# Order of a row maximum and a cached key slot on VectorE, in attention tiles of one piece

**Profiler page.** The page is one execution under the profiler, slowest core; times in us unless marked ns, Lnnn a source line. Parts: engine busy times, 40 slices in busy tenths (PEclk is TensorE's granted clock), DMA queues, the critical chain, the costliest instruction groups (busy, mean ns, idle before and its releaser), DMA issues.

```text
span 1996.1 us, 31645 instructions
## 1 busy us (share of the span) xinstructions
PE 1874.6 (94%) x9659; PEld 1163.2 (58%) x9659; DVE 1500.9 (75%) x3141; ACT 633.5 (32%) x1508; POOL 232.8 (12%) x420
## 2 busy tenths in 40 slices
PE   7999999999999999996888999999999999999997
PEld 4444455544445455554566667667666677766662
DVE  3588877767877787686757787788878888878753
ACT  2333333334444445453433312211222122212211
POOL 1000122211111111111151000000000000000031
PEclk9899999989999999998989999999999999999998
DMA  7354566644445443465448565546655555466473
GB/s 248 116 179 152 176 217 205 195 158 158 141 155 164 139 150 131 151 217 187 156 127 290 179 197 180 180 158 199 206 186 198 180 192 191 162 223 208 163 250 122
DMA packets 177566, 358.65 MB, mean 180 GB/s; under 512 B 21312, under 2 KB 38448, under 8 KB 177408
## 3 DMA queue, kind: packets, MB, share of 16 engines
q1 hardware_dynamic: 142464, 239.13, 36.8%
q0 software_dynamic: 34944, 117.58, 17.7%
HBM read 324.55 MB, written 32.08 MB: 179 GB/s over the span
## 4 chain that ended last, share of the span: by engine, by line
PE 73%; DVE 14%; ACT 5%; DMA 4%; issue 3%; SPq 2%; POOL 0%; DVEq 0%; ACTq 0%; POOLq 0%
PE PT L480 17%; PE PS L809 16%; PE PS L914 11%; PE PS L540 5%; PE PD L598 4%; PE PO L564 4%; DVE sc L1539 3%; DVE Kt L1534 3%; PE PT L549 3%; PE PS L976 2%; DMA Kt<-in_cache_k_dram 2%; ACT Pr L1145 2%; PE PS L737 1%; DVE negm L1555 1%; SPq L2226 1%
## 5 line engine op out<-in xcount | busy, mean ns | idle before, releaser
L480 PE MATMUL PT<-W,xT 128*128 128x512 f32 x960 | 434.5, 601 | 1.3 <-ACT xT L1108 1.3
L1534 DVE TENSOR_TENSOR Kt<-Kt,qb 128x1024 f32<-128x1024 f32 x256 | 312.0, 1219 | 55.7 <-DMA Kt<-in_cache_k_dram 54.5
L1539 DVE TENSOR_REDUCE sc<-Kt 128x16 f32<-128x1024 f32 x256 | 312.1, 1219 | 8.0
L809 PE MATMUL PS<-W,normw 128*128 128x256 f32 x1024 | 306.5, 381 | 0.0
L480 PEld LDWEIGHTS PT<-W,xT 128*128 128x128 f32 x960 | 178.5, 194 | 193.5 <-issue 191.4
L914 PE MATMUL PS<-region 128*128 128x512 f32 x512 | 233.7, 599 | 6.0 <-ACT region L1407 5.2
L809 PEld LDWEIGHTS PS<-W,normw 128*128 128x128 f32 x1024 | 195.9, 191 | 27.1
L1145 ACT ACTIVATE Pr<-PS,negm 128x512 f32<-128x512 f32 (+7 forms) x192 | 165.3, 864 | 124.1 <-DVE negm L1553 103.7
L809 PE MATMUL PS<-W,xbuf 128*128 128x256 f32 x512 | 155.9, 386 | 0.4 <-ACT region L1354 0.4
L540 PE MATMUL PS<-region,Q 64*128 64x512 f32 (+3 forms) x640 | 147.1, 570 | 9.0 <-ACT Pr L1145 9.0
L914 PEld LDWEIGHTS PS<-region 128*128 128x128 f32 x512 | 93.0, 192 | 104.0 <-issue 96.6
(11 more groups left out here) (388 smaller groups left out, 2413.7 us busy)
## 6 DMA issues: line engine op xcount, KB each, us to landing
Kt<-in_cache_k_dram SPq DMA_DIRECT2D x512, 256.0 KB, 2.9
Vt<-in_cache_v_dram POOLq DMA_DIRECT2D x192, 256.0 KB, 3.8
Vt<-in_cache_v_dram SPq DMA_DIRECT2D x136, 256.0 KB, 3.8
PTs<-in_cache_v_dram SPq DMA_DIRECT2D x68, 256.0 KB, 3.0
Pr<-in_cache_v_dram SPq DMA_DIRECT2D x34, 256.0 KB, 3.8
gw<-in_cache_v_dram SPq DMA_DIRECT2D x34, 256.0 KB, 4.3
W<-in_w_in_dram SPq DMA_DIRECT2D x4, 2048.0 KB, 19.2
xT_scratch<-xT POOLq DMA_DIRECT2D x16, 512.0 KB, 4.2
```

The source lines that it names most:

```text
L480: mm = pe.matmul(Pj, xT[:, c, :], W[:, b, c, :], start=(c == 0), stop=(c == DC - 1))
L809: mm = pe.matmul(PS[:, BANK[b], a], rowsx, W[:, b, c, a], start=(c == 0 and a.start == 0), stop=(c == DC - 1), skip_group_check=True)
L1534: link(ve.tensor_tensor(kp, kp, qb[:, :].unsqueeze(1).to_broadcast([P, 2, G]), ALU.mult))
L1539: ve.tensor_reduce(sc[:, g % 2, bass.ds(r16, 2), :].rearrange("p a c -> p (a c)"), kp.rearrange("p a (c d) -> p (a c) d", d=64), X, ALU.ad ...
```

**Timings so far.**

| | before |
|---|---|
| median of 3 runs | 2000.84 us (1998.18 to 2002.92) |
| profiled execution | 1997.75 us |
| its span | 1996.1 us |
| TensorE matmul busy | 1874.6 us (94%) |
| VectorE busy | 1500.9 us (75%) |
| ScalarE busy | 633.5 us (32%) |
| chain that ended last, by engine | PE 73%, DVE 14%, ACT 5%, DMA 4% |

**Computes.**

```python
def diff_attention(q, k, v, q_pos, k_pos, lam):
    ...
        s = jnp.einsum('bqhcd,bkhcd->bhcqk', qi.astype(F32), kf) * scale
        mask = k_pos[None, :] <= pi[:, None]
        p = jax.nn.softmax(jnp.where(mask, s, -jnp.inf), axis=-1)
        a = p[:, :, 0] - lam * p[:, :, 1]
        return jnp.einsum('bhqk,bkhv->bqhv', a, vf)
...
    k_past = cache_k[l][page_table].reshape(n_seq, n_pages * PAGE_SIZE, N_ATT_HEADS, 2 * ATT_HEAD_DIM)
    v_past = cache_v[l][page_table].reshape(n_seq, n_pages * PAGE_SIZE, N_ATT_HEADS, 2 * ATT_HEAD_DIM)
```

**Modification.** In one-piece tiles, for heads 0 to 2, VectorE's second key slot of the head is called behind the next head's row maximum (and, in head 2, behind `chain_x`), and no longer in front of it. Head 3 had this order already. Two-piece tiles are as before.

```diff
@@ -1802,12 +1802,12 @@
                             if opens:
                                 a_weights(g)
                             gate_a(t + 1)
-                        else:
-                            key_slot(t, s + 1, g)
                     if h == 2 and t + 2 < NT:
                         chain_x(t + 2)
                     if after_h:
                         row_max(*after_h)
+                    if not two and h < 3:
+                        key_slot(t, s + 1, g)
                     if h == 0 and t:
                         norm_a(t - 1)
                     if h == 3:
```

**Estimate beforehand.** The prediction took TensorE to bound the one-piece tiles, busy for 39.87 of 40 us. Six passages from head 0 to head 1 at 1.75 us add 10.5 us, for a forecast of 2011 us, range 2005 to 2015.

**After the run.** Run time went up by 0.74%.

The kernel with the change took 2012.08 us (median of 4 runs, 2005.47 to 2016.88), the kernel before in the same comparison 1999.51 us (1995.93 to 2002.92). The ratio is 1.0074, with a 95% interval of 1.004 to 1.0107: slower, by 8 to 21 us of 1999.5.

A forecast was written before the change was run, and what follows sets the result against it.

The forecast's parts named there:

- The mechanism: One-piece tiles: the moved slot stands between scores and next join, which gates TensorE; six passages lose 1.75 us each.
- In front of the row maximum the slot is free, since VectorE waits there for scores.: Before the next head's row maximum: the slot costs nothing, as VectorE still waits 2.54 us for scores in tile 6.
- the few tenths that were foreseen: Tile 2, head 0 to 1: the row maximum gains a few tenths of a us, taken off the stall.
- The price is the slot of 2.45 us less the slack of the join of head 1: Head 0 to 1: slack 0.83 us in tile 6, 0.15 in tile 2; stalls 1.6 and about 1.9 us.
- Tiles 1, 2, 3, 5, 6 and 7 pay, tiles 0 and 4 don't.: Six tiles lose 10.5 us; tile 0 has no normalization, tile 4 keeps its first key slot behind the join.
- From head 1 on the slot fits, by about 1 us.: One-piece tiles, from head 1 on: the moved slot should fit, with about 1 us to spare.
- TensorE has no later wait that gives the time back.: TensorE after the six passages: no later wait to give back the 10.5 us.
- The strongest way to no loss: shorter waits in tiles 0 and 4.: Tiles 0 and 4: earlier exponentials and denser key slots offset the six losses, ending at 2001 us; within 0.2% 0.11.

**Why the prediction was right.**

The forecast was 2011 us, 2005 to 2015, slower. It measured 2012.08 us, 12.6 us over the kernel before, ratio 1.0074 (1.004 to 1.0107). The mechanism was right. That the number is only 1 us off is partly luck: the forecast added 10.5 us, in the profiled execution the one-piece tiles lost 15.1 us, and the four runs lie between 2005.47 and 2016.88 us.

The main cause, shown: the change puts a key slot of 2.45 us between the scores of head 1 and its join, where the 3.4 us of normalization and another slot already stand, and TensorE, which bounds these tiles, waits for that join in six of them: 1.97, 2.21, 2.39, 1.60, 1.67 and 1.68 us. With the slot moved in head 0 alone all six waits were there, the one-piece tiles lost 12.8 of the 15.1 us, and the kernel took 2005.89 us against 1998.97. With the slot moved in heads 1 and 2 alone the six were gone, but for 0.45 and 0.19 us in tiles 1 and 2, and it took 1997.19 us. With all slots moved but the normalization put ahead of the row maximum they were gone too, and it took 1998.26 us.

Point by point:

- *In front of the row maximum the slot is free, since VectorE waits there for scores.* Right where it was read: in tile 6 that wait grew from 2.54 to 4.93 us, by one slot, and the row maximum came no sooner after the scores. In tiles 1 to 3 VectorE did not wait there before the change; the slot ended after the scores, and without it the row maximum of head 1 came 0.25 to 0.41 us sooner behind them, the few tenths that were foreseen.
- *The price is the slot of 2.45 us less the slack of the join of head 1, that is the time for which the join is ready before TensorE turns it.* Right, and close: for tile 6 a stall of 1.6 us was read from the trace before (2.45 less 0.83), 1.67 came; for tile 2 1.9, and 2.21 came.
- *Tiles 1, 2, 3, 5, 6 and 7 pay, tiles 0 and 4 don't.* Right: six new waits in just these tiles, and in tile 4 the old one of 0.71 us, unchanged. The sum was put at 10.5 us; the waits add up to 11.5, about 11.1 net of the 0.39 us that tile 3 waited before. That tile had no slack to take off.
- *From head 1 on the slot fits, by about 1 us.* Right for the joins: none of heads 2 and 3 made TensorE wait after the change, though the room is small: with the normalization put first the joins of head 2 in tiles 1 and 4 came 0.28 and 0.77 us late. The moved slots of heads 1 and 2 also delay the scaling of the next x, which the estimate left out; with all slots moved that cost about 0.7 us in tiles 2 and 3, and with head 0's slot alone nothing.
- *TensorE has no later wait that gives the time back.* Right: TensorE stays late by the full sum, 15.1 us, from tile 0's first products to the last turning of tile 7.
- What the sum lacked: a wait of TensorE can cost more than its length. Behind the waits of tiles 2 and 3 the granted clock fell to half, and the matmuls behind each took 1.6 us longer in all, 3.2 us in the profiled execution. With the slot moved in head 0 alone it happened behind one of the two. The Trainium skill's page "TensorE: Matmul & The Clock Gate", Part 1, says that a clock gate follows how busy the engine has been recently, and gives 1.2 and 2.4 GHz as its two states; the trace agrees, with 0.51 to 0.55 of full clock over stretches that were 1.00 before.
- *The strongest way to no loss: shorter waits in tiles 0 and 4.* It did not come: tile 4's wait is 0.71 us in both kernels, and in tile 0 TensorE's rows keep their distances to 0.01 us. VectorE's waits for key transfers did shrink, from 54.5 to 47.2 us over the whole kernel, but TensorE gained nothing from that in these tiles.

How much of the median's 12.6 us is waiting and how much is clock in a typical run stays open: single runs of the same kernel scatter by up to 19 us, and the clock's drops differ between the two traces that have the six waits. Much of the scatter goes with the clock: of 22 runs of the kernel before, the fastest (1990.51 us) was granted 0.985 on average and the slowest (2006.60 us) 0.975. The four runs of the kernel after were granted 0.978 to 0.984, no less, so the clock alone does not make their 12.6 us.

**What to carry to other kernels.**

Work that only fills an engine's wait belongs ahead of the instruction that waits; behind it, it stands in the chain that the wait ends, and costs its full length less the slack at the next hand-over. So look at both ends before moving such work: what the engine does in front of the dependent instruction (here 2.54 us of idle time were left after the slot), and how long before its use the result is ready (here 0.83 and 0.15 us). If the chain behind must take something on, something else has to come out of it: the 3.4 us normalization, which in tile 6 ran there without a wait, could go into the wait in exchange. The Trainium skill's page "Perfetto Trace Analysis", section Optimization Strategies, says that where the matmul engine is "idle waiting for other engines to finish their work", those that block the critical path are the ones to optimize. Here VectorE was one of them, for the six waits of 1.60 to 2.39 us. That VectorE is busy for 75% of the span in both kernels told nothing of it, but the rows at one hand-over did.

**What was not expected of the hardware.**

After 2.21 and 2.39 us without work TensorE's granted clock fell from 1.00 to about 0.5 and came back a few us later, although the engine was busy all the time in between; after the waits of 1.60 to 1.97 us for joins of head 1 it did not fall. A length that decides can't be read from this: with the slot moved in head 0 alone it fell after 2.22 us and not after 2.39 us, and at the opening of tile 8, in the kernel before, it fell behind a wait of 1.34 us, with one of 0.72 us some 2.7 us earlier (the second row is a stretch of 1 us: after the busy times of PE, PEld, DVE, ACT and POOL stands the granted clock, 0.50):

```profile
430.79 1.96 PE L540 MATMUL PS<-region,Q 64*128 64x512 f32 x4 [1.34 <-ACT Pr L1145]
431.00:432.00 1.00, 1.00 (x4) 0.18 (x2) 0.83 (x6) 0.58 (x1) 0.24 (x1) 0.50 0.00 0
```

In the kernel after the same two waits, at 440.08 and 442.76, left it at 1.00; it fell there at about 447 us, behind two more of 1.56 and 0.69 us.
